# One norm for queries, keys and values, softmax sums by one VectorE operation, and re-placed side work in an eight-core decoder kernel

## The edit

- The exponentials no longer write their sums; one VectorE reduction per unit sums all eight heads.
- The first attention layer's early norm is made without a gain, over the K and V range; the gains are multiplied into the K and V weights and the query weights (GpSimd during the up-projection before; VectorE for the second half of the query weights). Queries, keys and values read the same normed tile. The separate norm is dropped, and range m of K and V stands in the stage of the first attention layer's tile m.
- The down groups are placed by a table, one row per stage: how many groups stand before each step.
- In pooling, the two chunks of window four are made by GpSimd with shifted adds; the groups go in the order 0, 2, 3, 1; the first-token edges of all chunks are made together.
- In attention, the second norm's first half is split in two and its squares may start earlier; when no scores are left, VectorE makes the own-block mask in GpSimd's place.

```diff
-KV_RANGES = [(-132, 512), (512, 1280), (1280, 2048)]
+KV_RANGES = [(-132, 768), (768, 1408), (1408, 2048)]
+POOL_ORDER = (0, 2, 3, 1)
...
-    if l == 1 and m >= 1:
-        out.append(("kv", m - 1, 0))
-    if l == 2 and m == 0:
-        out.append(("kv", 2, 0))
...
+        if nl == N_A:
+            out.append(("kv", nm, 0))
...
-    steps = [(None, None, None, c, []) for c in range(5)]
+    steps = [(None, None, None, [c], []) for c in range(4)]
...
+GROUPS = [
+    [0, 2, 1, 1, 1, 1, 1, 1, 1, 0, 2, 2, 1, 2],
...
+    [0, 0, 1, 0, 2, 0, 0, 2, 1, 1, 1, 1, 1, 1, 1, 1, 1, 0, 0, 0, 0, 0, 0, 0, 1, 0, 0, 1],
...
+def plan_of(t):
     out = []
+    for k, n in enumerate(GROUPS[t]):
+        out += [-1] * n + [k]
+    return out[:-1]
...
                                 z = e.activation(out=ebuf[n_ % 3][0:nq, i, 0:129], in_=heads(u, nq)[:, k, 0:129], func=AF.Exp,
-                                                 bias=nmax[0:nq, n_ % 2, i:i + 1], accum_out=den[0:nq, n_ % 2, i:i + 1])
+                                                 bias=nmax[0:nq, n_ % 2, i:i + 1], accum_out=None)
...
                         e.wait_ge(free[u.p], u.rel)
+                        e.tensor_reduce(den[0:nq, k, :], ebuf[(n_ - 1 - (sc_u is not None)) % 3][0:nq, :, 0:129], mybir.AxisListType.X, ALU.add).then_inc(dsm, 1)
+                        e.wait_ge(dsm, nrc.n + 1)
                         e.reciprocal(rden[0:nq, k, :], den[0:nq, k, :]).then_inc(rcp, 1)
...
             def kv(i):       # ScalarE
-                e.wait_ge(mul, NFC * ((4, 5, 6)[i] + 1))
-                squares(ft_sq(0), 0, a, nA)
-                squares(ft_sq(1), 4, a, nA)
-                yield
-                squares(ft_sq(2), 0, mid, nB)
-                squares(ft_sq(3), 4, mid, nB)
-                yield
-                e.wait_ge(full[uA.p], uA.f0 + 2)
-                root(pair(uA, 0, nA))
-                yield
-                e.wait_ge(full[uB.p], uB.f0 + 2)
-                root(pair(uB, 0, nB))
...
             def kv(i):       # VectorE
-                e.wait_ge(rr, nrr.up())
-                for c in ALLC:
-                    apply(h[:, c, 0:nA], a, nA, "kvg", 0, c, pair(uA, 0, nA)).then_inc(kvs if c < 7 else free[uA.p], 1)
-                yield
-                e.wait_ge(rr, nrr.up())
-                for c in ALLC:
-                    apply(h[:, c, nA:nA + nB], mid, nB, "kvg", 0, c, pair(uB, 0, nB)).then_inc(kvs if c < 7 else free[uB.p], 1)
...
+                        if l == N_A:
+                            z = e.tensor_tensor(dst[:, c, t0 - base:t0 - base + n], x_sb[:, c, t0 + HX:t0 + HX + n], r, ALU.mult)
...
+                        if qc == 3 and l == N_A:          # VectorE, attn
+                            for k in range(8):
+                                z = e.tensor_scalar(w[:, k, :], w[:, k, :], vcol("n1g", 8 * l + k), None, ALU.mult)
...
+                        own = [(pdi, 1, mkd)] if sc_u is None else []
+                        for buf, k, s in [(ppr, 0, mkp)] + own:
...
+            def scale_w(k, n, gname, gi):                 # GpSimd, during up
+                z = e.tensor_scalar(w[:, k, :], w[:, k, :], vcol(gname, gi + k), None, ALU.mult)
...
+                def sums(c):                              # GpSimd, pool
+                    e.tensor_tensor(s, src[:, 16:T], src[:, 15:T - 1], ALU.add).then_inc(pst, 1)
+                    for k in (2, 3):
+                        e.wait_ge(pst, npt.up())
+                        e.tensor_tensor(s, s, src[:, 16 - k:T - k], ALU.add).then_inc(pst, 1)
+                    e.wait_ge(pst, npt.up())
+                    e.tensor_scalar(s, s, 0.25, None, ALU.mult).then_inc(pst, 1)
+                    e.wait_ge(pst, npt.up())
+                    for a, b in [(16, T)] if m > 0 else [(16, z0), (z0 + 16, T)]:
+                        z = e.tensor_tensor(src[:, a:b], psix[:, a:b], src[:, a:b], ALU.subtract)
```

More of the change, by code:

```diff
@@ L256, in steps_of @@
     return len(unit_steps(a, b)) + 7
[L259 to L267, removed]
-    out = []
[L269 to L288, removed]
+GROUPS = [
[11 rows of a table added]
+]
+def plan_of(t):
+    out = []
+    for k, n in enumerate(GROUPS[t]):
+        out += [-1] * n + [k]
+    return out[:-1]
 def early_steps(t, j):
@@ L366, in ft_sq @@
             return FTh[:, i * 2 * FW:(i + 1) * 2 * FW]
+        edge = [FT[:, i * 256:(i + 1) * 256].rearrange("p (c t) -> p c t", c=8) for i in range(2)]
+        emean = U[:, PO + 4 * hn1w:PO + 4 * hn1w + 256].bitcast(F32).rearrange("p (c t) -> p c t", c=8)
+        psix = FT[:, 3104:3104 + FW]
         ebuf = [FTh[:, i * 1088:(i + 1) * 1088].rearrange("p (h k) -> p h k", h=8) for i in range(2)]
@@ L550, in pool @@
                 yield
-                for g in range(4):
-                    if g == 0:
+                for i, g in enumerate(POOL_ORDER):
+                    if i == 0:
                         e.wait_ge(sfull[s % 2], 16 * (s // 2 + 1))
@@ L555, in pool @@
                         u = P.next()
-                        if dd == 0:
-                            e.wait_ge(pds, 8 * t + 2 * g + 2)
+                        if dd == 0 and g == 1:
+                            e.wait_ge(pdp, 2 * t + 2)
+                        elif dd == 0:
+                            e.wait_ge(pds, 5 * t + (1, 0, 3, 5)[g])
                         e.wait_ge(free[u.p], u.pre)
@@ L623, in attn @@
                         cl = qc % 4
-                        if cl == 0:
+                        if qc == 0 and l == N_A:
+                            e.wait_ge(wsc, nws.up())
+                        elif qc == 4 and l == N_A:
+                            e.wait_ge(wsq, m + 1)
+                        elif cl == 0:
                             e.wait_ge(sfull[s % 2], 16 * (s // 2 + 1))
@@ L687, in attn @@
                 n2A, n2B = mid2 - a2, e2 - mid2
-                o_group(s0, 1, 0, ms, mid, en)
-                o_group(s0, 1, 1, ms, mid, en)
+                for dc in (0, 1):
+                    o_group(s0, 1, dc, ms, mid, en)
                 yield
-                o_group(s0, 1, 2, ms, mid, en)
-                o_group(s0, 1, 3, ms, mid, en)
+                for dc in (2, 3):
+                    o_group(s0, 1, dc, ms, mid, en)
+                yield
+                for dc in (4, 5):
+                    o_group(s0, 1, dc, ms, mid, en)
                 uA = P.next(2)
@@ L697, in attn @@
                 yield
[L698 to L699 removed]
+                for dc in (6, 7):
+                    o_group(s0, 1, dc, ms, mid, en)
                 yield
[L701 to L702 removed]
                 yield
@@ L943, in pool @@
                 e.wait_ge(free[us[3][1].p], us[3][1].rel)
-                squares(ft_sq(1), 4, ms, nA)
-                squares(ft_sq(3), 4, mid, nB)
+                squares(ft_sq(1), 0, ms, nA)
+                squares(ft_sq(3), 0, mid, nB)
                 yield
@@ L980, in kv @@
                 for _ in v_allocs(i):
-                    u = P.next()
-                e.wait_ge(full[u.p], u.f0 + 1)
+                    P.next()
                 yield
@@ L993, in attn @@
                 upd = []
+                early_sq = False
                 n_ = nT = 0
-                for sc_u, tr_u, pr_u, qc, os_ in unit_steps(l, m):
-                    if qc is not None:
+                for sc_u, tr_u, pr_u, qcs, os_ in unit_steps(l, m):
+                    for qc in qcs:
                         u = P.next()
@@ L1049, in attn @@
                     upd.append(P.next())
+                uA = P.next(2)
+                e.wait_ge(free[upd[11].p], upd[11].rel)
+                squares(ft_sq_att(2), 0, mid2, n2B)
                 e.wait_ge(full[uA.p], uA.f0 + 2)
@@ L1061, in attn @@
                 yield
+                uB = P.next(2)
                 e.wait_ge(full[uB.p], uB.f0 + 2)
@@ L1214, in half_norm @@
                 n = t1 - t0
[L1215 to L1221 removed]
+                if cs[0] == 0:
+                    if hf == 0 and m > 0:
+                        e.tensor_copy(h[:, :, 0:2], carry2[:]).then_inc(car, 1)
+                        e.wait_ge(car, cr.up())
+                    e.wait_ge(rr, nrr.up())
+                for c in cs:
+                    z = apply(h[:, c, t0 - base:t0 - base + n], t0, n, "n2g", l * 8, c, ps)
+                    z.then_inc(hns if c < 7 else done[u.p], 1)
                     if c < 7:
                         hn.up()
[L1224 removed]
+                if hf == 1 and m < 2 and cs[-1] == 7:
                     e.wait_ge(hns, hn.n)
[L1226 removed]
+                    e.wait_ge(done[u.p], u.rel)
                     e.tensor_copy(carry2[:], h[:, :, en - base - 2:en - base]).then_inc(car, 1)
@@ L1237, in pool, with away, edges @@
                 us = []
+                ns.up()
+                def away(z, w0, w1):
+                    return [(w0, w1)] if m > 0 else [(w0, z), (z + 16, w1)]
+                def edges():
+                    if t > 0:
+                        e.wait_ge(mul, NFC * t)
```

(107 more changed lines are left out.)

188 lines of the change are left out of this document (79 added, 109 removed), and 9 rows, old and new, of the table GROUPS.

## What the kernel has to compute

```python
for l in range(4):
    h = rmsnorm(x, norm1_g[l])
    if l < 2:      # windows 2, 4, 8, 16, one for each group of 256 channels
        x = x + pool_mixer(h, pool_w[l], pool_scale[l])   # mean of window, minus token
    else:          # 16 heads of 64, 2 KV heads, window 128, one sink per head
        q = h @ w_q[l - 2] + b_q[l - 2]
        s = where(mask, q @ k.T * 64 ** -0.5, -inf)
        m = maximum(max(s), sink)
        p = exp(s - m)
        pr = p / (sum(p) + exp(sink - m))
        x = x + ((pr @ v) @ w_o[l - 2] + b_o[l - 2])
    h = rmsnorm(x, norm2_g[l])
    x = x + (silu(gate) * val) @ w_down   # gate, val = conv(h @ w_up)
    if l == 1:
        k, v = split(rmsnorm(x, kv_norm_g) @ w_kv + b_kv)
return rmsnorm(x, final_g)
```

## Baseline

| | |
|---|---|
| time, median of 3 runs | 2692.08 us (2686.37 to 3054.37) |
| the profiled execution | 2690.81 us, span 2689.3 us on its slowest core |
| spans of the 8 cores | 2662.3 to 2689.3 us |
| PE busy | 2459.0 us (91%) |
| DVE busy | 1789.6 us (67%) |
| ACT busy | 1296.1 us (48%) |
| POOL busy | 1062.9 us (40%) |
| chain that ended last | PE 69%, DVE 12%, ACT 10%, issue 5%, DMA 2%, POOL 1% |

### Its profile

One profiled execution on the slowest core, in us unless ns is written; L12 is line 12 of the kernel. 1 busy time (PEld: TensorE's weight loads), 2 busy tenths in 40 slices (PEclk: granted clock), 3 DMA queues, 4 the chain that ended last, 5 costly groups with the idle time before them and its releaser, 6 DMA issues.

```text
span 2689.3 us, 46106 instructions; the slowest of 8 cores (2662.3 to 2689.3 us)
## 1 busy us (share of the span) xinstructions
PE 2459.0 (91%) x16306; PEld 1525.5 (57%) x16310; DVE 1789.6 (67%) x2607; ACT 1296.1 (48%) x2346; POOL 1062.9 (40%) x890
## 2 busy tenths in 40 slices
PE   3999999999999999878997899999889989998998
PEld 1556666656666566434655566566446655654664
DVE  5776886867868778454764476658556854855673
ACT  2542634516336345463545364645554562646452
POOL 0440623415325234162533453635364452626240
PEclk9999999999999999979888899999899999999999
DMA  8566675666756666433664367457527754783595
GB/s 198 83 104 90 103 114 91 106 102 94 121 87 105 107 94 106 79 54 50 93 103 69 54 104 118 64 92 112 84 39 110 119 85 72 109 137 60 87 147 98
DMA packets 69503, 258.68 MB, mean 96 GB/s; under 512 B 7328, under 2 KB 16800, under 8 KB 66208
## 3 DMA queue, kind: packets, MB, share of 16 engines
q0 software_dynamic: 56736, 237.69, 57.3%
q1 hardware_dynamic: 12544, 18.04, 3.0%
HBM read 484.98 MB, written 8.39 MB: 183 GB/s over the span
## 4 chain that ended last, share of the span: by engine, by line
PE 69%; DVE 12%; ACT 10%; issue 5%; DMA 2%; POOL 1%; DVEq 0%; ACTq 0%; SPq 0%; POOLq 0%
PE ps L760 39%; PE ps L770 15%; PE ps L723 4%; PE ps L632 4%; ACT ft L1028 2%; DVE h L1171 2%; PE ps L783 2%; ACT ft L1103 2%; DVE ft L1456 2%; DVE U L1252 2%; DVE ft L1458 2%; ACT U L1028 1%; PE ps L500 1%; PE ps L660 1%; DVE nmax L1363 1%
## 5 line engine op out<-in xcount | busy, mean ns | idle before, releaser
L760 PE MATMUL ps<-h,wr 128*128 128x342 bf16 (+6 forms) x8448 | 1308.7, 317 | 17.6 <-DVE ft L1458 11.4
L760 PEld LDWEIGHTS ps<-h,wr 128*128 128x128 bf16 x8448 | 829.7, 99 | 491.4 <-issue 39.4
L1103 ACT ACTIVATE ft<-ps,vecs_sb 128x732 f32<-128x732 f32 (+5 forms) x528 | 491.0, 937 | 516.4 <-PE ps L760 511.7
L1741 POOL TENSOR_TENSOR G<-ft 128x732 bf16<-128x732 f32 (+5 forms) x264 | 444.2, 1683 | 668.8 <-DVE ft L1458 573.4
L1456 DVE SCALAR_TENSOR_TENSOR ft<-ps,vecs_sb,ft 128x732 f32<-128x732 f32 (+5 forms) x528 | 501.9, 951 | 194.3 <-ACT ft L1103 190.3
L770 PE MATMUL ps<-G,wr 128*128 128x366 bf16 (+9 forms) x3518 | 561.0, 318 | 0.7 <-DVE x_sb L1465 0.4
L1458 DVE SCALAR_TENSOR_TENSOR ft<-ps,vecs_sb,ft 128x732 f32<-128x732 f32 (+5 forms) x528 | 503.3, 953 | 56.5 <-DVE ft L1456 1.8
L770 PEld LDWEIGHTS ps<-G,wr 128*128 128x128 bf16 x3520 | 342.6, 99 | 208.2 <-issue 22.2
L1465 DVE TENSOR_TENSOR x_sb<-ps,x_sb 128x366 f32<-128x366 f32 (+6 forms) x192 | 99.4, 523 | 339.3 <-PE ps L770 256.5
L1561 POOL DMA_DIRECT2D wr<-w_up x264 | 153.7, 582 | 251.8 <-PE ps L770 240.3
L1107 ACT ACTIVATE ft<-ft 128x732 f32<-128x732 f32 (+5 forms) x264 | 208.0, 788 | 82.9 <-DVE ft L1458 81.1
(11 more groups left out here) (91 smaller groups left out, 1814.2 us busy)
## 6 DMA issues: line engine op xcount, KB each, us to landing
wr<-w_up POOLq DMA_DIRECT2D x264, 512.0 KB, 5.9
wr<-w_down POOLq DMA_DIRECT2D x92, 704.0 KB, 8.0
sw<-w_q POOLq DMA_DIRECT2D x12, 1024.0 KB, 10.0
sw<-w_o POOLq DMA_DIRECT2D x12, 1024.0 KB, 11.0
x_sb<-xT SPq DMA_DIRECT2D x2, 2928.0 KB, 12.3
sw<-w_pool POOLq DMA_DIRECT2D x6, 512.0 KB, 9.1
x_sb<-xT SPq DMA_DIRECT2D x4, 752.0 KB, 10.1
yT<-x_sb SPq DMA_DIRECT2D x16, 170.0 KB, 4.3
```

The lines of the kernel that those rows point to most:

```text
L760: z = e.matmul(pair(u, col, col + n), lhsT=uw[:, k, gv, :], rhs=h[:, k, a:a + n], start=k == 0, stop=k == 7)
L1103: e.activation(out=F_of(i)[:, 0:W], in_=pair(u, off + 2, off + 2 + W), func=AF.Identity, bias=vcol("cb", l * 44 + fc), scale=vcol("cw", cw ...
L1741: e.tensor_tensor(G[:, j, 0:W], F_of(i)[:, 0:W], F_of(i + 1)[:, 0:W], ALU.mult).then_inc(mul, 1)
```

## Forecast, written ahead of the run

Between up-projections TensorE was taken as the bound wherever its inputs come in time, and there it waits. Savings of 45 + 24 + 5 + 6 = 80 us took 2692 to 2612 us, range 2572 to 2652 us.

## Timing with the edit

New time over old: 0.9475, so faster.

The changed kernel takes 2547.64 us (median of 4 runs, 2546.24 to 2549.2) against 2690.19 us before on the same chip: a ratio of 0.9475, 95% interval 0.9456 to 0.9493, in which the one run of before that fell into the chip's slower state (3054.37 us) is left out. It is some 141 us faster (142 us between the two profiled executions); 80 us were forecast, and the time lies under the range.

The account below looks back on a forecast made before the run.

Parts of the forecast that it names:

- the one norm: Stages with K and V ranges: the separate norm leaves the path, statistics matmuls included, K and V matmuls remain; 45 us saved.
- the sums: Six attention stages: ScalarE's accumulator reads go, VectorE sums once per unit; only 4 us counted per stage, 24 us saved.
- the first tile: First tile's pooling, with no down groups to hide sums of four: GpSimd making them saves 5 us, unpriced.
- the table of down groups: Down groups placed by a table, one row per stage: 6 us saved, unpriced.
- the call of over 2% faster: Whole kernel: faster by over 2% at chance 0.78, against 0.18 for within 2% and 0.04 for slower.
- The prediction's way to be slower: Attention: VectorE's queue of sums, own masks, updates paces units; 20 us more per stage, near 2750 us; slower given 0.04.
- Sums of four on GpSimd in the pooling: Pooling: nothing in plain stages, where TensorE is busy 62.92 of 64.80 us; 5 us saved for the first tile.

## Afterwards

### Why the prediction was wrong: right direction, and the largest term was read as a remainder

The prediction was 2612 us, faster with a chance of 0.78, by 80 us: 45 for the one norm, 24 for the sums, 5 for the first tile and 6 for the table of down groups. It came out at 2547.64 us, a ratio of 0.9475 (0.9456 to 0.9493). A stage here is the time between two up-projections; in six of them the sixteen down groups of one tile alternate with the attention of the next. The main cause of the gain is the table. The kernel before with the table alone took 0.9705 of its time (0.9686 to 0.9724), 79 us less, and the changed kernel without the table took 0.9865 (0.9845 to 0.9884). The six attention stages together moved by 79.2 us in the first case and by 77.6 us in the second. So the call of over 2% faster came true by luck: without the table the kernel stays within 2%, and the terms that carried the call brought less than was forecast or nothing.

**The table of groups was given 6 us, "unpriced": this is the step that failed.** It was worth 79 us, and the rows of before had room for it. A plain attention stage took 127.80 us with TensorE busy for 113.59 us at a granted clock of 0.93, so 14.2 us were idle and some of the rest ran at a lower clock. The prediction looked for what else an engine would have to do less of, and took 4 of the 14.2 us. It did not ask what TensorE could do in that time. A unit is a chain from scores to exponentials, transposes, masks and products over four engines. In the changed kernel a step of it took 5.39 us with a down group of 3.3 us in it, and TensorE waited 0.33 us before the product; with the table undone a step without a group took 5.47 us, with waits of 1.02 and 3.21 us. In the kernel before such a step took 3.56 us, against 5.25 us with a group, so there half of a group's time or more was open. The placement of before left steps in the middle without a group and kept six or seven of the sixteen groups for the time from the first output projection on, where TensorE has other work; the table leaves two or three there. With the table alone, TensorE's idle time in the six stages fell from 135.4 to 91.7 us.

**The clock was not in the sum.** The same run shows TensorE's busy time in these stages fall too, from 746.1 to 710.6 us, 35.5 us, with the matmuls unchanged; the granted clock of the six was 0.89 to 0.95 before and 0.94 to 1.00 then. In the fifth stage it went from 0.95 to 1.00 (1.00 is 2.4 GHz; the mean under it has stretches at 1.2 GHz), and the busy time from 112.34 to 106.47 us. Before, sixteen matmuls of the output projection took 1.91 us there, and the next sixteen, behind a wait of 4.91 us, 3.57 us. So an idle time filled was worth almost twice its length. The Trainium skill, page "TensorE: Matmul & The Clock Gate", section "HAM oscillation — how this bites in real kernels", tells of a matmul kernel whose TensorE waits for a transfer after each short burst and starts every burst at the low clock. These stages agree, with 35.5 us, though the waits here are for other engines.

**The norm: 45 us forecast, 25 us by itself.** The forecast set 76.6 us by which three stages with a norm of their own were longer against the K and V matmuls that stay. With the one norm alone the kernel took 2646.16 us, 0.9908 (0.9889 to 0.9928). Right: the line of down groups, squares, root and copies goes, 11.9, 19.6 and 12.4 us in three stages. Mis-sized: what comes back. K and V were priced at 11.6 us per range at most; the third attention stage rose by 16.6 us, since the query weights that load after K and V and are then scaled made TensorE wait, 18.6 us in three stages. In the changed kernel that wait is gone: down groups stand among the queries. Some 3 of the 76.6 us were the lowered clock of one die: the second attention stage, read at 159.10 us there, took 155.43 us on core 4.

**The sums on VectorE: 24 us forecast, nothing gained.** Alone they gave a ratio of 1.0025 (1.0014 to 1.0036). ScalarE loses its 215 ns reads, but TensorE's wait for the exponentials, down from 64.4 to 38.3 us, reappears as a wait for VectorE's masks, up from 9.2 to 30.4 us, and for GpSimd, 11.5 us. With the accumulators put back in the changed kernel the attention stages came to 734.3 us in place of 749.0 us. The prediction's way to be slower, VectorE pacing the units, was the right mechanism for this term and wrong in size: 7.0 us over six stages, not 20 in each.

**Sums of four on GpSimd in the pooling: nothing forecast for the plain stages and 5 us for the first tile; they cost some 19 us.** The first stage, from the start, went from 65.9 to 66.7 us. The four plain pooling stages went from 259.6 to 281.0 us, and to 262.4 us with the sums of four back on VectorE. That TensorE, busy for 62.92 of 64.80 us, left nothing to bring holds for a gain, not for a loss: GpSimd also issues the loads of the down weights, and they stood behind 23 us of sums (14.5 us of waits in these four stages; the rest was not split).

**Not in the sum at all** was the split of the second norm in attention: output projections waited 22.8 us, six times, for its copies on VectorE before, 26.3 us with the table alone, and no longer in the changed kernel, with its table or without.

Together for the six attention stages, 132.5 us in all: 79.2 us table, 14.6 us norm by itself and about 18.6 us of its wait that the groups then fill, 22.8 us second norm, less 7.0 us for the sums. The terms come to 128.2 us, and 4.3 us stay open (12.0 us with the 14.7 us that the sums cost in the changed kernel). The split of the norm and the filled wait were read from waits and not tried alone, nor were the own masks on VectorE and the two query steps made one. Outside these stages the pooling loses 21.4 us and the stage before the first attention gains 7.7 us. Most of the rest of the 142 us between the profiled executions is one up-projection after the first attention stage: 124.70 us at a clock of 0.81 on core 0 before, 105.24 us on core 4, 104.80 us after. No term foresaw it, and it is not shown to be the change's; without it some 121 us are left, still well over 80.

### What to carry to other kernels

Where independent dense work is interleaved with a latency-bound pipeline, place it by the steps that wait and not by an even share: one block in each step whose chain is longer than TensorE's own part, none where projections already fill it, and price it from the idle time and the clock of the stage's window. Before work moves to an idle engine, look at what its queue carries besides, above all the issue of loads, and at which engine the next wait in the same loop belongs to.

### What the hardware showed that was not expected

**VectorE slowed beside GpSimd.** VectorE in the first plain pooling stage, two lines of the changed kernel (operation, count, busy us, mean ns) and then the same two with the sums on VectorE:

```profile
L1265 DVE TENSOR_TENSOR_SCAN U<-U 128x748 f32<-128x748 bf16 x4 | 9.2, 2312 | 0.0
...
L1268 DVE SCALAR_TENSOR_TENSOR U<-U 128x732 bf16<-128x732 f32 x4 | 6.3, 1580 | 0.4
```

```profile
L1263 DVE TENSOR_TENSOR_SCAN U<-U 128x748 f32<-128x748 bf16 x6 | 10.2, 1705 | 0.0
...
L1266 DVE SCALAR_TENSOR_TENSOR U<-U 128x732 bf16<-128x732 f32 x6 | 5.5, 921 | 0.6
```

While GpSimd adds, a scan takes 2,312 ns in place of 1,705 and the difference 1,580 ns in place of 921: four chunks cost VectorE 15.5 us, six cost it 15.7 us, so moving a third of the work relieved it of nothing. The Trainium skill, page "GPSIMD Engine Reference", section "1. Specifications", says that GpSimd shares its SBUF interfaces with VectorE, with contention when VectorE reads two inputs from SBUF; both operations do, and the trace agrees.

**A multiplication by a constant was GpSimd's dearest operation there**: 3,246 ns for 732 elements, against 2,081 ns for an addition of two tensors of that length. In the stage before the attention the same multiplication took 2,514 ns; what sets its length was not tried.

**A whole die's clock.** At 0.81 cores 0 to 3 of the kernel before kept TensorE busy for every one of 90 us (1290 to 1380), while cores 4 to 7 ran theirs at 1.00 (2.4 GHz); no other up-projection of that run was at 0.81, and what set it off was not tried.
